# The gathered picks of a PEER layer, taken in pairs on ScalarE and TensorE

### What does this kernel compute?

```python
s = jnp.einsum('nhpd,pkd->nhpk', qh, sub_keys)            # scores against 2 x 128 sub-keys, 8 heads
sv, si = lax.top_k(s, K)                                  # K = 16
cand = (sv[:, :, 0, :, None] + sv[:, :, 1, None, :]).reshape(PEER_BLOCK, PEER_HEADS, K * K)
...
fv, fpos = lax.top_k(cand, K)
eidx = jnp.take_along_axis(cidx, fpos, axis=-1)
gate = jax.nn.softmax(fv, axis=-1)
act = jax.nn.gelu(jnp.einsum('nd,nhkd->nhk', xblk, u_tab[eidx]), approximate=False)
return jnp.einsum('nhk,nhkd->nd', (gate * act).astype(xblk.dtype), v_tab[eidx])
```

### What does the change do?

ScalarE and TensorE do nothing with a pick in an even step. In an odd step ScalarE waits for the dot of that step, takes one Gelu over two columns, scales each of the two by its gate, and then writes the two diagonals; TensorE does both sums, one after the other. Gathers, dots, slots (six) and diagonals (four) stay as they were.

```diff
@@ TensorE
-                    pe.wait_ge(sig["diag"], i * PICKS + c + 1)
-                    for half in range(2):
-                        mm = nc.tensor.matmul(psum[:, half], diag[:, c % 4], ring[:, c % N_SLOTS, 1, half * 512:(half + 1) * 512], start=c == 0, stop=c == picks_of(i) - 1)
-                    mm.then_inc(sig["summed"], 1)
+                    for d in (c - 1, c) if c % 2 else ():
+                        pe.wait_ge(sig["diag"], i * PICKS + d + 1)
+                        for half in range(2):
+                            mm = nc.tensor.matmul(psum[:, half], diag[:, d % 4], ring[:, d % N_SLOTS, 1, half * 512:(half + 1) * 512], start=d == 0, stop=d == picks_of(i) - 1)
+                        mm.then_inc(sig["summed"], 1)
                 if n is not None:
                     search(n, c)
                 sample(i, c)
@@ ScalarE
-                    act.wait_ge(sig["dots"], i * PICKS + c + 1)
-                    chain.link(a.activation(weight[:, c:c + 1], dots[:, c:c + 1], ACT.Gelu))
-                    chain.link(a.activation(weight[:, c:c + 1], weight[:, c:c + 1], ACT.Copy, scale=gate[:, c:c + 1]))
-                    before = i * PICKS + PICKS + c - 3
-                    act.wait_ge(sig["summed"], before)
-                    a.activation(diag[:, c % 4], spread, ACT.Copy, scale=weight[:, c:c + 1]).then_inc(sig["diag"], 1)
+                    both = (c - 1, c) if c % 2 else ()
+                    if both:
+                        act.wait_ge(sig["dots"], i * PICKS + c + 1)
+                        chain.link(a.activation(weight[:, c - 1:c + 1], dots[:, c - 1:c + 1], ACT.Gelu))
+                        for d in both:
+                            chain.step(a.activation(weight[:, d:d + 1], weight[:, d:d + 1], ACT.Copy, scale=gate[:, d:d + 1]))
+                        chain.wait()
+                        act.wait_ge(sig["summed"], i * PICKS + PICKS + c - 3)
+                    for d in both:
+                        a.activation(diag[:, d % 4], spread, ACT.Copy, scale=weight[:, d:d + 1]).then_inc(sig["diag"], 1)
```

### Where does the old version spend its time?

How to read it: one execution, slowest core, us unless ns; L and a number is a source line. 1 busy time by engine, 2 the same in 40 slices (tenths; PEclk the granted TensorE clock), 3 DMA queues, 4 the chain that set the end, 5 groups by cost and what they waited for, 6 DMA issues and landing times. The chain is left out here.

```text
span 4587.2 us, 39156 instructions
## 1 busy us (share of the span) xinstructions
PE 3502.3 (76%) x12528; PEld 1821.8 (40%) x12528; DVE 2417.8 (53%) x5637; ACT 1489.2 (32%) x4287; POOL 1221.1 (27%) x1141
## 2 busy tenths in 40 slices
PE   1787885847766887887888788778788788878877
PEld 0544553624543442342343344334234234334422
DVE  0343343313336675576467467456556646746744
ACT  0223222123312333333333333333343333433333
POOL 0000000010002333433334334333333433433433
PEclk6888887678877999999999999999999989989999
DMA  9940001390045999999999999999999999999999
GB/s 378 339 142 27 14 20 41 6 333 20 7 162 213 413 396 379 399 389 367 399 393 390 370 403 378 369 406 390 384 397 383 380 393 391 406 320 399 392 377 371
DMA packets 217936, 1391.90 MB, mean 303 GB/s; under 512 B 42118, under 2 KB 42694, under 8 KB 72722
## 3 DMA queue, kind: packets, MB, share of 16 engines
q0 software_dynamic: 161760, 1158.84, 63.1%
q1 hardware_dynamic: 52698, 147.85, 10.0%
q10 hardware_dynamic: 3296, 83.01, 5.1%
HBM read 1362.56 MB, written 98.33 MB: 318 GB/s over the span
## 5 line engine op out<-in xcount | busy, mean ns | idle before, releaser
L1344 PE MATMUL psum<-mem 128*128 128x512 f32 x4352 | 2148.9, 624 | 581.8 <-ACT mem L1428 581.2
L1237 POOL DMA_INDIRECT mem<-in_experts,mem x1088 | 1189.9, 1094 | 2415.4 <-PE psum L1344 1890.1
L1604 DVE CUSTOM_DVE_ANT_0 mem<-mem 128x1024 f32<-128x1024 f32 x1088 | 1313.7, 1221 | 763.7 <-DMA mem<-in_experts,mem 754.9
L1344 PEld LDWEIGHTS psum<-mem 128*128 128x128 f32 x4352 | 780.1, 195 | 1601.1 <-ACT mem L1428 866.2
L1424 ACT ACTIVATE mem<-mem 128x1 f32<-128x1 f32 x1088 | 219.2, 201 | 1646.2 <-DVE mem L1604 1645.2
L1428 ACT ACTIVATE mem<-mem 128x128 f32<-128x128 f32 x1088 | 436.8, 401 | 35.7
L544 PE MATMUL psum<-mem 128*128 128x512 f32 (+3 forms) x864 | 350.9, 559 | 10.1 <-ACT mem L484 10.1
L1285 PEld LDWEIGHTS psum<-mem 128*128 128x128 f32 x2304 | 305.8, 196 | 126.0 <-issue 124.9
L1425 ACT ACTIVATE mem<-mem 128x1 f32<-128x1 f32 x1088 | 320.2, 294 | 35.3
L1285 PE MATMUL psum<-mem 128*128 128x128 f32 x2304 | 308.0, 279 | 0.7 <-ACT mem L1368 0.7
L544 PEld LDWEIGHTS psum<-mem 128*128 128x128 f32 (+1 forms) x864 | 160.4, 208 | 175.7 <-issue 162.0
(11 more groups left out here) (261 smaller groups left out, 2429.8 us busy)
## 6 DMA issues: line engine op xcount, KB each, us to landing
out_k_s<-in_cache_k ACTq DMA_DIRECT2D x8, 4080.0 KB, 103.3
out_v_s<-in_cache_v ACTq DMA_DIRECT2D x8, 4080.0 KB, 115.1
mem<-in_w_ada SPq DMA_DIRECT2D x24, 1024.0 KB, 12.1
mem<-in_keys_t SPq DMA_DIRECT2D x40, 512.0 KB, 8.3
mem<-in_vals SPq DMA_DIRECT2D x40, 512.0 KB, 8.2
mem<-mod_rows SPq DMA_DIRECT2D x34, 512.0 KB
mem<-in_experts,mem POOLq DMA_INDIRECT x1088, 9.4
mem<-in_w_in ACTq DMA_DIRECT2D x8, 1796.0 KB, 30.4
```

The lines of the kernel that those rows point to most:

```text
L1237: pool.indirect_dma_start(out=ring[:, s].rearrange("p a n -> p (a n)"), out_offset=None, in_=ins["experts"][:, :], in_offset=bass.Indirect ...
L1344: mm = nc.tensor.matmul(psum[:, half], diag[:, c % 4], ring[:, c % N_SLOTS, 1, half * 512:(half + 1) * 512], start=c == 0, stop=c == picks ...
L1604: v.tensor_tensor_reduce(row, row, h2, 1.0, 0.0, ALU.mult, ALU.add, dots[:, c:c + 1]).then_inc(sig["dots"], 1)
```

### What were the times without the change?

| | |
|---|---|
| median of 3 runs | 4591.16 us (4583.01 to 4596.07) |
| the profiled execution | 4588.64 us, span 4587.2 us |
| mean granted TensorE clock | 0.912 |
| PE, DVE, ACT, POOL busy | 76%, 53%, 32%, 27% of the span |
| sum of picks on PE (L1344) | 2148.9 us busy, 581.8 us idle before them, 581.2 of that until ACT L1428 |
| dots on DVE (L1604) | 1313.7 us busy, 763.7 us idle before them, 754.9 of that until a gather has landed |
| Gelu on ACT (L1424) | 1088 of 201 ns, 1646.2 us idle before them |
| gathers (L1237) | 1088, mean 1.06 MB each, 9.4 us (median) from issue to landing |

### What was expected?

The prediction took the transfer (11.1 us per four picks) and the search's ring of waits as limits, the ring growing to 15.0 us. 500 us for the search plus 15 for tile ends gave 5110 us, 8 in 10 between 4970 and 5280.

### Did it help?

The edit cost 16.2% of the run time.

The changed kernel takes 5338.93 us (median of 4 runs) against 4593.61 us for the kernel before in all its runs up to then: a ratio of 1.1619, 95% interval 1.1584 to 1.1655. One of the four was a slow run, 6042.55 us at a granted clock of 0.651; it has no part in the ratio, and without it the median would be 5331.95 us, so that differences from 5338.93 are uncertain by some 7 us. The direction was forecast; the size was 745 us where 519 were forecast, and the time lies 59 us above the range.

A forecast was written before the change was run, and what follows sets the result against it.

The forecast's parts named there:

- ring of waits: Key search, picks 30 to 93: query product, query copy, score product and top-16 wait on each other; 11.8 us before.
- the transfer: DMA gathers of 1 MB a pick, engines 0.99 busy: 2.8 us a pick, 11.1 us for four picks.
- TensorE's search work of an odd pick now stands behind two sums instead of one: Key search on TensorE: query product and score product at odd picks both take in two sums, 3.6 us each time.
- the two sums mostly run while TensorE waits anyway: Key search: ring stays under the transfer's 11.1 us, only saved ScalarE time is left, about 4570 us; faster 0.03.
- The length of the new ring: Key search, score product to score product: 15.0 us in four picks, against 11.1 to 11.8 before.
- The two sums, forecast as 3.6 us: TensorE's sums of a pair, 3.6 us, counted twice in the new ring: before the query product and before the score product.
- 500 were forecast: Search loss: 3.9 us more in each of 16 search steps in 8 tiles, 3.9 x 128 = 500 us.
- The 15 us for tile ends: Outside the search: pairs hold slots some 2.7 us longer, which six slots still cover; 15 us added for tile ends.
- Removing 544 Gelus: ScalarE: the change removes one 0.2 us Gelu per pair, on an engine that has room.

### Why the prediction had the direction right and the size wrong

**The main cause.** In the change ScalarE makes the diagonals of both picks only after the dot of the later one. In the key search VectorE's top-16 stands between the two dots, and it waits for TensorE's score product; TensorE's query and score products in turn stand behind the sums. So both sums of a pair fall into a ring of waits that before held only the later one: from the score product to the next sum it is 4.54 us (median) where it was 0.27. Moving one wait shows it, ScalarE's Gelu of an even pick until the dot of the odd one: in a kernel in which TensorE alone works in pairs, and which took 4595.5 us, it gave 5152.3 us, 557 us with the same products and copies. The changed kernel, 5338.9 us, is 187 us slower still. By its trace the even pick's diagonal is there made only after the query copy as well, so that TensorE stands idle for 1.41 us behind the second query product, where the kernel with the one wait moved starts its sums at once. The whole is 745 us over the kernel before. Of them 258 us are TensorE's clock, which falls in the new idle time (below).

**That the ring of waits, and no longer the transfer, would set the pace of the search was right.** The search took 17.0 us a step of four picks after the change and 11.5 before, and its DMA share fell from 0.97 to 0.74. Begun one pick later, with the pairs and the six slots as they were, it took 10.7 us a step and the kernel 4561.7 us. That excludes the other reading, that pairs hold their slots too long for the gathers to keep up.

**"TensorE's search work of an odd pick now stands behind two sums instead of one" named the wrong engine.** It is a true description of the program, but the first of two sums costs the ring nothing if it can run while TensorE waits for the second's diagonal. With TensorE alone in pairs the kernel took 4595.5 us against 4591.8, no difference. With ScalarE alone in pairs it took 5501.6 us. The forecast had named this way out itself, that the two sums mostly run while TensorE waits anyway; it holds as long as ScalarE goes pick by pick. I had checked which sums precede a product in TensorE's list, and not when each of them could start. The sum of the forecast hid this: it starts both sums behind the later dot and ScalarE's joint work, and so counts what ScalarE's pairing does, though the sentence blames TensorE's.

**The length of the new ring, forecast as 15.0 us in four picks, was nearly right for a TensorE near full clock.** With idle time filled by products that nobody reads, the ring measured 14.6 us. The two sums, forecast as 3.6 us by the rows of before, were 3.70 us there.

**The step that failed is the sums' duration in the changed kernel.** The forecast took the 1.8 us of a sum from the kernel before, in a stretch with a granted clock near 1.00, and never asked what the new idle time would do to the clock. In the changed kernel the pair of sums behind a score product took 6.0 us on average instead of 3.6. In the turn looked at closely TensorE stood idle for 4.96 us before it, and the pair took 5.65 us: its weight loads stand 0.85 us apart for most of its length and 0.43 us apart at its end. These are the two levels of the clock, 1.2 and 2.4 GHz. The kernel before has the same in single places:

```profile
2403.08 3.78 PE L1344 MATMUL psum<-mem 128*128 128x512 f32 x4 [3.70 <-ACT mem L1428]
```

One sum took 3.78 us there, after 3.70 us of idle time, instead of 1.98. Not every such idle time did this: of twelve of 3.5 to 4 us ahead of sums in its last stage, five were followed by a sum of 3.3 to 3.8 us and five by one of 1.98 us. With 3.6 us of unread products put into the idle time of fifteen search steps a tile, 432 us of added work, the pair took 3.83 us on average, and the kernel 5081.2 us, 258 us less. The Trainium skill, "TensorE: Matmul & The Clock Gate", section "HAM oscillation — how this bites in real kernels", describes this pattern for waits on DMA: a wait in every turn of a loop throttles the engine again and the next products start cold. The trace agrees, with a wait on ScalarE and VectorE in the place of the DMA. The Trainium skill, on the same page in section "What's actually happening", puts the penalty of warming up at under 1% of a typical kernel span. Here, where the fall came back in nearly every search step, it was 258 of 5339 us, 4.8%, and the measurement decides.

**That 5110 us would have been 29 us off without the clock is luck.** With the idle time filled the kernel took 5081.2 us, but two terms of the forecast were wrong in opposite ways. By the starts of VectorE's dots, picks 30 to 97 of a tile, which hold all sixteen search steps, took 193.8 us before and 244.4 with the unread products, 8 x 50.6 = 405 us in all, where 500 were forecast. The forecast set its 15.0 us against the transfer's 11.1, and the steps had in fact taken 11.5. The rest of the kernel lost 74 us between the same two profiled executions, where 15 were forecast.

**The 15 us for tile ends, with six slots that still cover the longer hold outside the search, were too few.** The stretches between searches grew from 201.8 to 212.3 us a tile. A part of this is still the search: picks 94 to 97, where its last step ends, took 21.5 us a tile instead of 14.2, and picks 98 to 112 took 41.2 instead of 38.1. With TensorE alone in pairs the stretches were 201.7 us, with the one wait moved as well 215.2 us, so this too goes with sums that start late. With the search begun one pick later and pairs kept it was 206.9 us. How much of it is held slots and how much the clock (0.91 against 0.96 in one such stretch) was not separated.

**Removing 544 Gelus brought little here.** ScalarE's busy time fell by 225 us, on an engine 32% busy. The pairs with the search begun at pick 31 were 0.6% faster than the kernel before and 1.2% faster than single picks with the search begun there. Whether that is ScalarE's saved time or the sums in a row was not tried.

### What carries over to other kernels?

When two items are batched on an engine, look for what runs between their inputs becoming ready; if that stands in a ring with the batch's own consumer, the batch takes the first item out of idle time and into the ring. Ask of every instruction ahead of a product not only whether it precedes it, but when at the earliest it could run. And wherever a new wait leaves TensorE idle for several microseconds in every turn, price the products behind it at the slow clock too; here beginning the search one pick later, a single constant, took the whole 745 us back.

### What did the runs show of the hardware that was not expected?

- Work that nobody reads made the kernel faster: 960 matmul records of filler, 432 us busy, brought 5338.9 us down to 5081.2, because the sums behind them ran at full clock (634 instead of 703 ns a record).
- Idle times before the sums of 3.47 us (one wait moved to the later dot) and 4.96 us (the changed kernel) were followed by pairs of sums of 5.40 and 5.65 us; after 1.41 us of idle time the pair took 3.70 us.
- In the search stretch of the pairs with the search begun at pick 31 the DMA engines moved 411 GB/s, against 388 in that of the kernel before, both at a DMA share near full (1.01 and 0.97).
